# Convolution weights of a hybrid decoder layer, laid out with the tap index innermost

### What does this kernel compute?

```python
u = glu_a * jax.nn.sigmoid(glu_g)
cv, new_buf = causal_dwconv(u, conv_buf, w_dw, b_dw)     # 1024 channels, 31 taps
cv = jax.nn.silu(layernorm(cv, g_ln, b_ln))
y_b = (cv * jax.nn.silu(z_b)) @ w_b_out
```

### What does the change do?

The last two axes of `wc` trade places: a buffer of 128 x 20 matrices x 128 columns becomes 128 x 128 columns x 20 matrices. A matrix that TensorE loads has its columns 20 elements (40 bytes) apart, and the VectorE instruction that builds it writes with that stride. Values, sizes, waits and counts of instructions are the same.

```diff
-    wc = [over(rT0, 4736 + 5120 * h, f"wc{h}", [128, 20, 128], BF16, 14976) for h in range(2)]
+    wc = [over(rT0, 4736 + 5120 * h, f"wc{h}", [128, 128, 20], BF16, 14976) for h in range(2)]
...
-                        w = wc[h][:, i * 5 + b, :]
+                        w = wc[h][:, :, i * 5 + b]
...
-                TT(out=wc[h][:].rearrange("p t (c o) -> p t c o", c=16), in0=diag.rearrange("p (c o) -> p c o", c=16).unsqueeze(1).broadcast_to([128, 20, 16, 8]),
+                TT(out=wc[h][:].rearrange("p (c o) t -> p t c o", c=16), in0=diag.rearrange("p (c o) -> p c o", c=16).unsqueeze(1).broadcast_to([128, 20, 16, 8]),
```

### What does the profiler show before the change?

How to read it: one execution, slowest core, us unless ns; L and a number is a source line. 1 busy time by engine, 2 the same in 40 slices (tenths; PEclk the granted TensorE clock), 3 DMA queues, 4 the chain that set the end, 5 groups by cost and what they waited for, 6 DMA issues and landing times.

```text
span 862.8 us, 17040 instructions; the slowest of 8 cores (860.9 to 862.8 us)
## 1 busy us (share of the span) xinstructions
PE 832.3 (96%) x5832; PEld 478.5 (55%) x5832; DVE 506.7 (59%) x836; ACT 402.4 (47%) x820; POOL 225.1 (26%) x369
## 2 busy tenths in 40 slices
PE   4899999999999999999999999999999999999995
PEld 1446667777765666664444455456665444444542
DVE  2669304766648633665588692276784764346568
ACT  2476444556758404432356644346675840120243
POOL 2510105555320202110176001156542000000045
PEclk9999999999999999999999999999999999999998
DMA  8876643666566898958544979776678439949003
GB/s 208 165 128 98 99 70 49 105 114 112 104 96 113 125 206 169 236 124 176 99 120 142 172 164 194 177 143 103 121 124 173 72 56 186 242 152 178 18 37 160
DMA packets 52151, 114.91 MB, mean 133 GB/s; under 512 B 26002, under 2 KB 30226, under 8 KB 45923
## 3 DMA queue, kind: packets, MB, share of 16 engines
q0 software_dynamic: 17872, 63.49, 46.9%
q1 hardware_dynamic: 34196, 50.35, 19.3%
HBM read 145.96 MB, written 19.65 MB: 192 GB/s over the span
## 4 chain that ended last, share of the span: by engine, by line
PE 92%; DVE 2%; issue 2%; DMA 2%; ACT 1%; POOL 0%; SPq 0%; DVEq 0%; ACTq 0%; POOLq 0%
PE ps L322 51%; PE ps L345 19%; PE ps L333 6%; PE ps L425 5%; PE pst L372 3%; DMA xa<-x_p 2%; PE ps L724 2%; PE ps L628 1%; PE ps L450 1%; PE ps L578 1%; PE ps L598 1%; PE ps L597 1%; PE ps L354 0%; PE ps L396 0%; PE pst L406 0%
## 5 line engine op out<-in xcount | busy, mean ns | idle before, releaser
L322 PE MATMUL ps<-hA,slab 128*128 128x384 bf16 (+1 forms) x1344 | 211.5, 317 | 2.1 <-ACT zr L925 1.4
L322 PE MATMUL ps<-hB,slab 128*128 128x512 bf16 x896 | 198.3, 379 | 0.0
L322 PEld LDWEIGHTS ps<-hA,slab 128*128 128x128 bf16 x1344 | 129.9, 98 | 76.7 <-issue 3.8
L322 PEld LDWEIGHTS ps<-hB,slab 128*128 128x128 bf16 x896 | 87.3, 98 | 100.1 <-issue 0.4
L1322 POOL DMA_DIRECT2D slab<-wslab x48 | 28.7, 601 | 286.6 <-PE ps L322 158.0
L1398 POOL DMA_DIRECT2D rep<-ur x128 | 67.2, 560 | 91.3 <-DVE ur L1149 47.5
L1147 DVE TENSOR_TENSOR ur<-sg,ps 128x384 bf16<-128x384 bf16 (+2 forms) x40 | 23.2, 581 | 83.2 <-PE ps L322 83.2
L345 PE MATMUL ps<-slab,x1T 128*128 128x512 bf16 x256 | 58.5, 379 | 0.0
L322 PE MATMUL ps<-za,slab 128*128 128x384 bf16 (+2 forms) x320 | 58.3, 342 | 0.0
L938 ACT ACTIVATE gT<-ps 128x384 bf16<-128x384 f32 (+2 forms) x40 | 20.8, 522 | 79.3 <-PE ps L322 79.1
L345 PE MATMUL ps<-slab,mT 128*128 128x512 bf16 x256 | 57.5, 379 | 0.2 <-DVE mT L1273 0.2
(11 more groups left out here) (187 smaller groups left out, 1327.2 us busy)
## 6 DMA issues: line engine op xcount, KB each, us to landing
slab<-wslab POOLq DMA_DIRECT2D x48, 1024.0 KB, 14.2
xt<-x_p SPq DMA_DIRECT2D x16, 512.0 KB, 13.9
S0f<-sgla SPq DMA_DIRECT2D x16, 512.0 KB, 12.5
gss<-S0f SPq DMA_DIRECT2D x16, 512.0 KB, 6.1
y_p<-xt SPq DMA_DIRECT2D x15, 512.0 KB, 2.6
xa<-x_p SPq DMA_DIRECT2D x8, 512.0 KB, 15.1
S0b<-sgla POOLq DMA_DIRECT2D x16, 256.0 KB, 8.5
xb<-x_p SPq DMA_DIRECT2D x8, 512.0 KB, 13.8
```

What stands on the lines that cost most here:

```text
L322: ins = pe.matmul(p[:, 0:n], lhsT=sl[:, k * 512 + off:k * 512 + off + 128], rhs=src[:, k, c0:c0 + n], start=(k == 0), stop=(k == 7))
```

### How long did it take before?

| | |
|---|---|
| median of 2 runs | 865.78 us (864.11 to 867.45) |
| profiled execution | 863.91 us, span 862.8 us on the slowest core |
| TensorE matmul busy | 832.3 us, 96% |
| TensorE weight load busy | 478.5 us, 55% |
| VectorE busy | 506.7 us, 59% |
| chain that ended last | TensorE 92%, VectorE 2% |
| L1125, the writing of `wc` | 32 times, mean 1,484 ns, 46.2 us |
| L425, convolution matmuls | 640 times, mean 218 ns; its weight loads mean 97 ns |

### Did it help?

| | before | after |
|---|---|---|
| median | 865.78 us | 1202.62 us (1202.39 to 1202.86, 2 runs) |
| ratio | | 1.39, 95% interval 1.386 to 1.394 |
| profiled span | 862.8 us | 1201.3 us |
| TensorE matmul busy | 832.3 us | 890.2 us |
| VectorE busy | 506.7 us | 821.7 us |

A forecast was written before the change was run, and what follows sets the result against it. TensorE was taken as the bound, VectorE only just ahead. Slower wc writes (29 us) and weight loads (22 and 6 us), partly hidden under waits, summed to about 45 us, giving 910 us, range 884 to 1000 us.

The forecast's parts named there:

- TensorE as the bound: In both convolution passes TensorE is busy almost without a gap, so it bounds the kernel where the change acts.
- VectorE only just ahead of it: Second pass: wc writes end at 592.95, the first near 591.5; convolution starts at 592.34, its second half 1.1 us later.
- the size of the slower write: VectorE's strided write of wc: 1.4 us more for each of 32 writes, 29 us over eight blocks in each pass.
- the slower rate: VectorE multiply of 512 elements: 685 ns with one 4-byte operand, 405 ns with 2-byte ones; 0.55 ns more an element.
- a slower load: TensorE's strided weight loads: 70 ns more for each of 320 first-pass pairs (22 us), 20 ns per second-pass single (6 us).
- stated worst case, 996 us: TensorE's loads pay 1.4 ns for each of 128 columns, 180 ns; the passes grow by 90 and 40 us.
- the same factor of about three, to some 75 ns: TensorE weight load, at most 40 ns now, slows like its strided moving read: 90 ns against about 57 for 128 contiguous columns.
- The sum of 29 and 28 us: Slower wc writes (29 us) and slower weight loads (22 us and 6 us), together put at about 45 us.
- some 12 us hidden under the waits: Part of the slower TensorE loads' cost was said to hide under the waits for wc, leaving about 45 us in all.

### Why was the prediction wrong?

The main cause of the measured outcome is VectorE's strided write: an instruction of 2,560 elements went from 1.48 to 11.5 us, 4.4 ns an element. With that write alone, and loads in a row, the kernel took 1197.5 us against 863.6 (the full change: 1202.6).

- **What bounds, and how little room there is.** The prediction had TensorE as the bound and VectorE only just ahead of it, by 0.5 to 0.8 us in the block that it read. That held: TensorE waited for the weights 32 times, once for each write, where it had waited once. A VectorE busy for 59% of the span could still not take a slower instruction at this place.
- **The step that failed: the size of the slower write.** It said "I expect the strided write to fall to the slower rate, 0.55 ns more for each of 2,560 elements, so 1.4 us more for each of 32 writes", which gave 29 us. Measured: 10.1 us more for each, 322 us over the 32. The rate it used was read from a multiply of which one operand has 4 bytes and whose result is written in a row; here the pace followed how far apart the elements are written. About the rate that it used came at a stride of 4 bytes (3.0 us a build, 905.4 us in all), and even there the time grew by 42 us and not by 29, with TensorE waiting 32.2 us for the weights. At 8 bytes a build takes 5.7 us and the kernel 1025.0 us, at 20 bytes 11.5 us and 1208.5 us.
- **Evidence that was read on one side only.** The trace before had a strided read on TensorE that took 1.4 ns a column, over three times the usual, and the prediction drew from it a slower load. It didn't ask whether a write on VectorE would suffer likewise. Its stated worst case, 996 us, was again one of slow loads. No row before had a strided write of many elements in 2 bytes, so the size couldn't be read there; the range of 884 to 1000 us was too narrow for a term without a row. But a warning stood in the trace before, in two groups of ScalarE on the same buffer:

```profile
L775 ACT ACTIVATE Eb<-Lt 128x1024 f32<-128x1024 f32 x8 | 16.5, 2065 | 15.5 <-DVE qt L1088 8.2 <-DVE qt L1090 7.3
L768 ACT ACTIVATE Lt<-Lt 128x1024 f32<-128x1024 f32 x4 | 4.2, 1059 | 0.4
```

L768 reads its 1,024 elements in a row, L775 reads as many 32 bytes apart, and takes 2.0 ns an element instead of 1.0. The two compute different functions, and no run here takes that stride away alone, so it's a reading and not a test.

- **The strided load.** A load was to slow "by the same factor of about three, to some 75 ns", for 28 us in all. The two don't go together: three times the 40 ns that it gave a load now would be 120. With the strided load alone the kernel took 878.6 us, 1.7% more (1.5% to 1.9%), or 15 us: about 62 ns a load. In the full change it added about 5 us. The sum of 29 and 28 us was also set down as 45, with some 12 us hidden under the waits and no working for them.
- **A term that was missing: the clock.** While TensorE stood still for about 9 us before each half of a block, its granted clock fell (in the block that was read) from 1.00 to 0.50, that is from 2.4 to 1.2 GHz, and the matmuls after the wait began at the lower level. TensorE was busy for 57.9 us more with the same work; with the strided write alone it was 55.9 us more, so nearly all of that goes with the waits, not with the loads. No kernel here held the clock up while it kept the waits, so this share is read from the traces. Waits (277.5 us more) and busy time (57.9 us more) make 335 of the 338.5 us by which the span grew.
- **A rival that falls.** GpSimd's small operations were drawn out beside VectorE's long writes (last section), so the two might have slowed each other. With each build cut into ten instructions at a stride of 20 bytes, GpSimd was busy for 261.1 us instead of 495.0, and still a build took 11.5 us and the kernel 1208.5.

The Trainium skill, in "Advanced Engine Details and Errata", section "SBUF Cachelines", says that SBUF, the on-chip memory where these buffers lie, has lines of 16 bytes and that an access that enters a new line each time pays for it. The strides tried here are in keeping with that: a write at 20 bytes costs 4.5 ns an element, one at 40 bytes no more. The same section asks for at least two hits on a line to absorb the latency. For VectorE's 2-byte writes two were not enough: at two elements to 16 bytes each still costs 2.2 ns, and only at four is the cost near 1.2. In "VectorE: DVE Perf Modes", section "What auto-detection actually checks", the Trainium skill asks for 16-bit data and a step of one element in every operand for the double rate. At a stride of 2 elements the write here went from 0.55 to 1.2 ns an element, and by that rule the trace agrees.

### What carries over to other kernels?

Keep the innermost axis of a VectorE result in a row, and let TensorE's load have the stride if one of them must: of the two halves of this change the strided write alone cost 334 us, the strided load alone 15. Where the layout leaves VectorE the choice of a strided write or strided reads, the reads were the cheaper here (995.2 us against 1202.6), but still far from free. Price a stride in bytes for each operand and engine by itself, and where no row has such a write, give the term a wide range or find its price first. Where VectorE is only a microsecond ahead of TensorE, a slower write can be paid twice, in the wait and in the clock after it.

### What else the runs showed

GpSimd's small operations stretch to the length of VectorE's write. Before, the power of 4 numbers at L1329 took 1.04 to 1.05 us; after, the line of the trace for all of L1329, most of it of 1 number, and one instance with 4 numbers on the timeline of GpSimd are:

```profile
L1329 POOL TENSOR_TENSOR small<-small,neghalf x51: 549/577/11957, 8.7 to 1196.6; 128x1 f32<-128x1 f32 x32, 128x4 f32<-128x4 f32 x16, 64x1 f32<-64x1 f32 x2, 128x2 f32<-128x2 f32 x1
```

```profile
222.34 11.96 POOL L1329 TENSOR_TENSOR small<-small,neghalf 128x4 f32<-128x4 f32 x1 [0.21 <-POOL small L1326]
```

It began 0.2 us after the second of two writes of VectorE (at 222.1), and ended 0.4 us after that write did (at 233.9). With each build cut into ten instructions, at a stride of 20 bytes, the same operation ended with the short instructions:

```profile
216.50 1.74 POOL L1331 TENSOR_TENSOR small<-small,neghalf 128x4 f32<-128x4 f32 x1 [0.21 <-POOL small L1328]
```

So it is held up by the length of one VectorE instruction and not by that of the build. The Trainium skill, in "SBUF — State Buffer", section "Who interferes with whom", says that a VectorE instruction with two inputs in SBUF contends with GpSimd's reads, and by that rule the trace agrees. None of this is on the chain that ended last (GpSimd has 0% of it). But GpSimd also issues a part of this kernel's transfers, in order with its other work: the operation above ended at 234.30 us, and the transfer of the next taps (L1375) was issued only at 234.46, so a long VectorE instruction can hold those back too.
